# A decoder layer on eight cores: gates and queries first, far tokens last, rotary keys and pairs of heads in column halves, attention pipelined by one head

## The chip, the cores and the metric

The kernel runs on the eight cores of one Trainium2 chip, with no communication between them. Each core has a matrix engine (TensorE, PE in the tables, its weight loads PEld), a vector engine (VectorE, DVE), a scalar engine (ScalarE, ACT), GpSimd (POOL) and a queue engine (SyncE, SP) that issues the transfers here. Each engine works through its own instructions in the order written, and waits for semaphores of the others. The metric is the device time of the slowest core in microseconds.

## The reference

One step of one decoder layer in float32, for a prompt of 1024 tokens and 8 samples of 8 tokens each:

```python
m, ... = token_mixer(rms_norm(x, g_pre_mix), ...); x = x + rms_norm(m, g_post_mix)
xa = cross_attend(rms_norm(x, g_pre_x), mem_k, mem_v, p); x = x + rms_norm(xa, g_post_x)
f, ... = conv_glu_ffn(rms_norm(x, g_pre_ffn), ...); x = x + rms_norm(f, g_post_ffn)
# token_mixer
q_a, c_raw, pe_raw, glu_a, glu_b = split(h @ w_in, [384, 256, 32, 512, 512])
q = rms_norm(q_a, g_q_a) @ w_q_b          # 8 heads of 64 + 32 (rotary)
c_new = rms_norm(c_raw, g_kv_a); pe_new = rope(pe_raw)    # latent and rotary key of each token
attn = softmax over latent keys, values expanded with w_uv
u = glu_a * sigmoid(glu_b); cv = silu(layer_norm(causal depthwise conv(u), width 31))
out = concat([attn, cv]) @ w_out
```

The outputs are the two results, the new latents and rotary keys, the convolution states and the keys and values of the 256 memory tokens.

## The kernel before

Each core owns 128 prompt tokens and one sample (8 tokens). Features lie on the 128 partitions, tokens along the free dimension. "Near" tokens (168: 32 of history, 128 own, 8 of the sample) need everything; the other 864 prompt tokens ("far") need only their latent and rotary key, which all cores compute for all tokens. All large weights are cut into units of 128 x 1024 (512 KB) that one queue (SP) brings in one order into a ring of 7 slots; a slot is refilled once the last matmul that reads it has ended. Each 128 x 128 float32 block is one LDWEIGHTS and one MATMUL in the source, and two of each in the trace.

The stages, with the names that the trace shows:

- Units 0 to 7 are the convolution's gates and values (`glu`), 8 to 10 the compressed queries (`qa`), 11 and 12 the latent (`key0`, `key1`), 13 the rotary key (`key2`, whose 128 columns hold the 32 features four times over: three straight, one with its halves swapped). The `key` matmuls go over three chunks of tokens, 432 + 432 far and 168 near (L322). The first far chunk of `key0` follows the arrival of the far tiles.
- The root mean squares are sums by a matmul with ones (`total`, L282), a square root on ScalarE (L711) and a reciprocal on VectorE (L968). The latent is scaled by the far tokens' factor when it leaves PSUM (`key_in`, L1052), then squared, summed (L1086), and scaled once more.
- The convolution has 31 taps over four tiles of 128 channels. VectorE does two tiles with one instruction a tap (`taps`, L1064, in two pieces of 32 and 30), GpSimd two tiles with a product for each (L1418) and one addition for both (L1422).
- The sample's attention over 2048 past tokens is done on the latents (L446 to L457, L541). The prompt's heads are expanded: keys (`expand_keys`, L398), values (`values`, L468).
- The loop over 8 heads: `scores(hd)` (L494); VectorE adds the mask (L1184) and takes the maximum over the key tiles (L1188); TensorE turns it (`turn_top`, L504), VectorE reduces and spreads it on a diagonal (L1192, L1195), TensorE broadcasts it (`spread_top`, L513); VectorE subtracts (`lower`, L1202), ScalarE exponentiates (L871), and TensorE multiplies with the values of the head before (`attend(hd - 1)`, L521). The value tile of a head has 64 columns of values and 64 of ones, so that the same matmul gives the denominators.
- Between them stands `memory(n)`, one unit of the memory tokens' keys or values in three partial products (L414, L430). Its weights are split into a high part (ScalarE, L835) and a low part (GpSimd, L250), in one pair of buffers: unit n + 1 is split only when the matmuls of unit n have ended.
- Then come the output projection `m` (L273), cross-attention, and the feed-forward part. The change leaves these as they are.

Of the kernel before, what the change touches and what calls it, by code (L numbers as in the profile page):

```python
# [56 lines left out]

UNITS_IN, UNITS_Q, UNITS_KV = 14, HEADS * KQ // 8, 2 * KD
# [26 lines left out]

S_BANKS, TOP_BANK, O_BANK, K_BANKS, MEM_BANK = [0, 1, 2], 3, 4, [5, 6], 7


KU_DVE = KU // 2
TAPS = KU_DVE * CONV_W  # L90
TAPS_FIRST = 32
# [21 lines left out]
def build(nc, A):  # L113
    with ExitStack() as top:
# [12 lines left out]
        early_root = sb("early_root", [P, 1])  # L127
# [6 lines left out]
        mix = sb("mix", [P, KD, MAIN])  # L134
        mem_k, mem_v = sb("mem_k", [P, KD, N_MEM]), sb("mem_v", [P, 2, D_MODEL])
# [5 lines left out]
        with ExitStack() as mixer:  # L141
# [11 lines left out]
            new_mask, tap_part = mx("new_mask", [DEC_S, R]), mx("tap_part", [P, KU - KU_DVE, NEAR])  # L153
            with ExitStack() as front:
# [6 lines left out]
                key_part = far_sq[:, :, :].rearrange("p a c -> p (a c)")[:, 0:ALL]  # L161

            causal, kh = mx("causal", [P, KEY_TILES, QUERIES]), mx("kh", [P, 4, SEQ])
            v = mx("v", [P, KEY_TILES, HEADS // 2, 3 * VH])
            s = mx("s", [P, 2, KEY_TILES, QUERIES])
# [8 lines left out]
            v_flat = v[:, :, :, :].rearrange("p a b c -> p (a b c)")  # L174
# [3 lines left out]
            q_part = s[:, :, :, :].rearrange("p a t q -> p (a t q)")[:, 0:6 * MAIN].rearrange("p (a n c) -> p a n c", a=2, c=MAIN)  # L178
# [75 lines left out]
        def _(pe):  # L254
# [55 lines left out]
            key_banks = [[0, 1, 2], [3, 7, 4], [5, 0, 1]]  # L310
            for j, n in enumerate(C_UNITS + [PE_UNIT]):
                w = weights(n)

                for i in [2, 0, 1] if j == 0 else range(len(CHUNKS)):
                    at, width = CHUNKS[i]
                    name = f"key{j}_{i}"
                    fill(name, key_banks[j][i])
                    for k in range(KD):
                        if j == i == 0:
                            pe.wait_ge(sem("h_far"), k + 1)  # L320
                        src = far[:, k, at:at + width] if i < 2 else h[:, k, :]
                        mm = nc.tensor.matmul(acc(name, 0, width), w[:, k, :], src, start=k == 0, stop=k == KD - 1)  # L322
                    mm.then_inc(full(name), 1)
                    if (j, i) == (0, 0):

                        pe.wait_ge(sem("far_summed"), KD - 1)
                        for half in range(2):
                            far_at, far_w = CHUNKS[half]
                            total(f"far_total{half}", 4 + half, [far_sum[:, far_at:far_at + far_w]], far_w)
                        pe.wait_ge(sem("qa_squared"), KQ)  # L330
                        total("qa_total", 6, [q_sq[:, q_k, :] for q_k in range(KQ)], MAIN)
                    if (j, i) == (2, 0):

                        pe.wait_ge(sem("c_summed"), 1)
                        for part_of, (c_at, c_w) in enumerate(CHUNKS):
                            total(f"c_total{part_of}", [2, 3, 7][part_of], [c_sq[:, 0, c_at:c_at + c_w]], c_w)
                        pe.wait_ge(sem("mem_summed"), 3)
                        total("mem_total", 4, [mem_sq[:, 0, :]], N_MEM)
                last_of_unit[n] = name


            pe.wait_ge(sem("qn_made"), KQ)
            for t in range(3):
                name = f"q{t}"
                fill(name, 5 + t)
                for hd in range(3 * t, min(3 * t + 3, HEADS)):
                    for k in range(KQ):
                        n, b = divmod(hd * KQ + k, KD)
                        mm = nc.tensor.matmul(acc(name, hd % 3 * MAIN, MAIN), weights(Q_AT + n)[:, b, :], qn[:, k, :],  # L349
                                              start=k == 0, stop=k == KQ - 1)  # L350
                        last_of_unit[Q_AT + n] = name
                mm.then_inc(full(name), 1)


            def turn_past(n):

                name = f"past{n}"
                fill(name, n % 4)
# [8 lines left out]
            for n in range(PER_ROW // 2 + 1):  # L367
                turn_past(n)

# [33 lines left out]

            def memory(n, bank=MEM_BANK, between=None):

                hi, lo, _ = w_parts(n)
                pe.wait_ge(sem("w_lo_made"), n + 1)
                if n < KD:  # L410
                    fill(f"mem{n}", bank)
                    for k in range(KD):
                        for j, (w, of) in enumerate(((hi, mem_hi), (hi, mem_lo), (lo, mem_hi))):
                            mm = nc.tensor.matmul(acc(f"mem{n}", 0, N_MEM), w[:, k * P:(k + 1) * P], of[:, k, :],  # L414
                                                  start=k == j == 0, stop=(k, j) == (KD - 1, 2))
                    mm.then_inc(full(f"mem{n}"), 1)
                    return
                pair, half = divmod(n - KD, 2)
                name, width = f"mem_v{pair}", 2 * P


# [50 lines left out]
            for t in range(4):  # L472
                values(t)
# [1225 lines left out]
```

## Time and profile before

Three runs took 449.95, 448.62 and 449.54 us, median 449.54.

| | us |
|---|---|
| median of three runs | 449.54 |
| the profiled execution: span of the slowest core (core 5) | 461.2 |
| the profiled execution: span of core 0 | 445.3 |
| TensorE busy on core 5 | 437.6 (95%) |
| VectorE busy on core 5 | 252.5 (55%) |
| ScalarE busy on core 5 | 132.6 (29%) |
| GpSimd busy on core 5 | 134.6 (29%) |

The execution that was profiled has no time of its own beside these spans. Six of its cores were granted a mean clock of 0.91 to 0.92 and span 457.8 to 461.2 us; cores 0 and 1 had 0.98 and span 445.3 and 443.8 us, a little under the timed runs. So the rows below are those of core 0 where nothing else is said. A busy TensorE means that some matmul was under way, not that it ran at its peak.

### The profile page before, as it was taken

The numbers are of one execution on the slowest core, as the hardware profiler recorded it, in microseconds if no ns is written. First come the engines' busy times: TensorE is split into PE (matmuls) and PEld (weight loads), VectorE is DVE, ScalarE is ACT, GpSimd is POOL, SyncE is SP. The second block draws the span as 40 slices with busy tenths as digits, with TensorE's granted clock in tenths as the row PEclk, the third lists the DMA queues.
The fourth block names the chain that finished last, engine by engine and source line by source line (L and its number), as shares of the span: only waits on it lengthen the run. The fifth ranks groups of instructions, "written<-read, shape, count | busy, mean of one in ns | idle before, by whom it ended". The sixth has DMA issues, their size and how long they took to land.

```text
span 461.2 us, 7500 instructions; the slowest of 8 cores (443.8 to 461.2 us)
## 1 busy us (share of the span) xinstructions
PE 437.6 (95%) x3001; PEld 391.3 (85%) x3001; DVE 252.5 (55%) x491; ACT 132.6 (29%) x275; POOL 134.6 (29%) x150
## 2 busy tenths in 40 slices
PE   7989996999989999999979999999999999999993
PEld 6877563798737979788969999999999999999993
DVE  2473898899965246576762353551557655540003
ACT  2433301056424032444343612413331111110120
POOL 1200899999994104233220210001010000000011
PEclk9999999888888678888878999999999999999998
DMA  7999940290110501111213999215779999996981
GB/s 183 326 330 279 350 153 2 80 282 5 48 45 0 70 1 47 45 47 47 88 50 96 292 330 322 103 50 175 237 239 286 280 282 277 281 288 196 275 271 50
DMA packets 25874, 78.52 MB, mean 170 GB/s; under 512 B 5680, under 2 KB 7760, under 8 KB 25328
## 3 DMA queue, kind: packets, MB, share of 16 engines
q1 hardware_dynamic: 25616, 75.68, 53.7%
q0 software_dynamic: 224, 2.36, 1.6%
q8 instruction: 24, 0.39, 0.4%
q14 instruction: 10, 0.08, 0.1%
HBM read 76.89 MB, written 1.14 MB: 169 GB/s over the span
## 4 chain that ended last, share of the span: by engine, by line
PE 72%; DVE 18%; DMA 5%; ACT 2%; POOL 1%; issue 1%; SPq 0%; DVEq 0%; ACTq 0%
PE ps L273 27%; PE ps L700 9%; DVE cv L1064 6%; PE ps L430 4%; PE ps L398 4%; PE ps L521 4%; PE ps L322 4%; DMA ring<-in_units 4%; PE ps L414 3%; PE ps L494 2%; PE ps L541 2%; PE ps L468 2%; PE ps L619 2%; PE ps L282 2%; PE ps L649 2%; PE ps L349 1%
## 5 line engine op out<-in xcount | busy, mean ns | idle before, releaser
L273 PE MATMUL ps<-h,ring 128*128 128x138 f32 (+2 forms) x976 | 120.2, 284 | 2.5 <-DMA ring<-in_units 2.2
L273 PEld LDWEIGHTS ps<-h,ring 128*128 128x128 f32 x976 | 117.6, 189 | 4.5 <-issue 2.0
L1418 POOL TENSOR_SCALAR tap_part<-u,vecs 128x168 f32<-128x168 f32 x60 | 48.4, 817 | 2.8
L700 PE MATMUL ps<-hid,ring 128*128 128x136 f32 x352 | 40.9, 279 | 0.0
L700 PEld LDWEIGHTS ps<-hid,ring 128*128 128x128 f32 x352 | 40.8, 190 | 0.0
L1462 POOL TENSOR_TENSOR sq<-sq 128x138 f32<-128x138 f32 (+1 forms) x18 | 9.1, 507 | 105.0 <-ACT sq L889 105.0
L250 POOL TENSOR_TENSOR w_lo<-ring,w_hi 128x1024 fp32r<-128x1024 f32 x9 | 21.3, 2371 | 55.9 <-ACT w_hi L835 55.9
L322 PE MATMUL ps<-far,ring 128*128 128x432 f32 x96 | 36.0, 532 | 0.0
L968 DVE RECIPROCAL inv_root<-root 128x138 f32<-128x138 f32 (+1 forms) x4 | 4.1, 1013 | 56.5 <-ACT root L711 56.4
L322 PEld LDWEIGHTS ps<-far,ring 128*128 128x128 f32 x96 | 18.4, 194 | 15.6 <-issue 15.2
L1422 POOL TENSOR_TENSOR cv<-cv,tap_part 128x336 f32<-128x336 f32 x30 | 29.9, 996 | 2.5
L1064 DVE SCALAR_TENSOR_TENSOR cv<-u,vecs,cv 128x168 f32<-128x168 f32 x60 | 27.3, 530 | 0.0
L954 ACT ACTIVATE act_g<-fconv 128x128 f32<-128x128 f32 (+1 forms) x44 | 9.0, 251 | 62.3 <-DVE fconv L1364 62.3
L889 ACT ACTIVATE sq<-ps 128x138 f32<-128x138 f32 (+1 forms) x24 | 6.8, 285 | 53.8 <-PE ps L700 35.2
L1483 POOL COPY last<-g 128x44 f32<-128x44 f32 x1 | 0.2, 222 | 72.0 <-DVE g L1350 72.0
L494 PEld LDWEIGHTS ps<-q,kh 96*128 96x128 f32 x128 | 18.2, 222 | 2.4 <-issue 2.1
L835 ACT ACTIVATE w_hi<-ring 128x1024 fp32r<-128x1024 f32 x16 | 16.9, 1054 | 11.6 <-PE ps L430 7.1
L414 PE MATMUL ps<-mem_hi,w_hi 128*128 128x256 f32 x64 | 20.2, 315 | 0.0
L521 PE MATMUL ps<-s,v 128*128 128x130 f32 x128 | 19.6, 320 | 0.0
L1184 DVE SCALAR_TENSOR_TENSOR s<-ps,causal 128x390 f32<-128x390 f32 (+1 forms) x24 | 11.7, 513 | 14.3 <-PE ps L494 14.3
L414 PE MATMUL ps<-mem_hi,w_lo 128*128 128x256 f32 x64 | 19.4, 303 | 0.0
L414 PE MATMUL ps<-mem_lo,w_hi 128*128 128x256 f32 x64 | 19.4, 303 | 0.0
(250 smaller groups left out, 831.0 us busy)
## 6 DMA issues: line engine op xcount, KB each, us to landing
ring<-in_units SPq DMA_DIRECT2D x122, 512.0 KB, 5.7
far<-in_far_t SPq DMA_DIRECT2D x8, 432.0 KB, 14.5
mem_v<-in_mem_t SPq DMA_DIRECT2D x1, 1024.0 KB
xk_s<-in_cache_k_t SPq DMA_DIRECT2D x1, 1024.0 KB, 9.5
xv_s<-in_cache_v_t SPq DMA_DIRECT2D x1, 1024.0 KB, 12.3
near<-in_near_t SPq DMA_DIRECT2D x4, 168.0 KB, 5.9
causal<-in_causal SPq DMA_DIRECT2D x1, 520.0 KB, 5.5
ring<-in_units SPq DMA_DIRECT2D x2, 256.0 KB, 5.6
```

The source lines that it names most:

```text
L250: engine.tensor_tensor(lo[:, :], ring[:, mem_unit(n) % RING, :], hi[:, :].bitcast(F32), ALU.subtract).then_inc(sem("w_lo_made"), 1)
L273: mm = nc.tensor.matmul(acc(name, 0, width), w[:, k, :], src[:, k, at:at + width], start=k == order[0], stop=k == order[-1])
L322: mm = nc.tensor.matmul(acc(name, 0, width), w[:, k, :], src, start=k == 0, stop=k == KD - 1)
L398: mm = nc.tensor.matmul(acc(name, 0, 512), uk[:, p, l, :], c[:, l, i * 512:(i + 1) * 512], start=l == 0, stop=l == KC - 1)
L414: mm = nc.tensor.matmul(acc(f"mem{n}", 0, N_MEM), w[:, k * P:(k + 1) * P], of[:, k, :], start=k == j == 0, stop=(k, j) == (KD - 1, 2))
L430: mm = nc.tensor.matmul(acc(name, m * width, width), of[:, k, m * P:(m + 1) * P], w[:, i * width:(i + 1) * width], start=k == j == m == 0, ...
L494: mm = nc.tensor.matmul(acc(name, t % 3 * QUERIES, QUERIES), kh[0:96, hd % 4, t * P:(t + 1) * P], q[0:96, hd, 0:QUERIES], start=True, stop ...
L521: mm = nc.tensor.matmul(acc(f"o{hd}", 0, QUERIES), v[:, t, hd // 2, hd % 2 * VH:hd % 2 * VH + P], s[:, hd % 2, t, :], start=t == 0, stop=t ...
L700: mm = nc.tensor.matmul(acc(name, 0, OUT), weights(DOWN_AT + n)[:, b, :], hid[:, k, :], start=k == 0, stop=k == KF - 1)
L1064: nc.vector.scalar_tensor_tensor(to, of, scale, to, ALU.mult, ALU.add).then_inc(sem("tapped"), 1)
L1418: nc.gpsimd.tensor_scalar(tap_part[:, k - KU_DVE, :], of, scale, None, ALU.mult).then_inc(sem("pool_products"), 1)
L1422: nc.gpsimd.tensor_tensor(cv[:, mine, :], cv[:, mine, :], tap_part[:, :, :], ALU.add).then_inc(sem("pool_tapped"), 1)
```

## The change

In words, in the order of the program:

- The far tokens' transfers are moved behind the units of gates, queries and latent, and the query units (14 to 16) ahead of the last four far tiles and of unit 13. The lower half of the `rope` tile gets a part of its own.
- TensorE does the near chunks of both latent units first, then goes over the far tiles as they arrive, with all four (unit, chunk) sums open at once; the heads' queries come after the second far tile.
- The latent isn't scaled by the far tokens' factor any more: it is copied, and the eps inside the second norm is corrected by a matmul with a constant (`eps_ones`) for each chunk (L388 of the new file). The far factor is only needed for the rotary keys, and its two reciprocals move behind the latent's.
- The rotary keys use only 64 of the unit's 128 columns; the two far chunks go to the upper and the lower half of the array's columns, alternating (`rotary_far`).
- Convolution: VectorE does one tile (31 taps in two sums, even and odd, and one addition) in one piece before the sample's maximum; for the other three, ScalarE makes the products (3 a tap) and GpSimd adds them (one addition of 504 columns a tap). ScalarE's products stand between its other instructions, one to three taps at a time.
- `memory(0)`, the memory's norm and its splits are moved ahead of the sample's attention.
- Attention: the scores of head hd + 1 are computed ahead of `spread_top(hd)`; the heads are multiplied with their values in pairs, one in each half of the columns, with 64 columns each and no ones; GpSimd (for the last head VectorE) sums the exponentiated tiles, and two 64-column matmuls with ones give the denominators (`total_keys`). The buffers of `s` are four instead of two.

The core of the diff:

```diff
-KU_DVE = KU // 2
+KU_DVE = 1
...
+            def rotary_far(k):
+                for i, rows in ((0, UPPER), (1, LOWER)):
                     at, width = CHUNKS[i]
+                    mm = nc.tensor.matmul(acc(f"key2_{i}", 0, width, rows), weights(PE_UNIT)[:, k, 64:128],
+                                          far[:, k, at:at + width], start=k == 0, stop=k == KD - 1)
...
+            for k in range(KD // 2):
+                rotary_far(k)
+            pe.wait_ge(sem("c_summed"), 1)
...
-            def attend(hd):
-                pe.wait_ge(sem("exped"), hd + 1)
...
+            def attend(pair):
+                pe.wait_ge(sem("exped"), 2 * pair + 2)
...
                 for t in range(KEY_TILES):
+                    for j, rows in enumerate(sides):
+                        hd = 2 * pair + j
+                        nc.tensor.matmul(acc(name, 0, QUERIES, rows), v[:, t, hd * VH:(hd + 1) * VH], s[:, hd % 4, t, :],
+                                         start=t == 0, stop=t == KEY_TILES - 1)
...
             for hd in range(HEADS):
-                scores(hd)
+                if hd + 1 < HEADS:
+                    scores(hd + 1)
+                spread_top(hd)
                 memory(MEM_EARLY + hd)
+                if hd % 2 == 0 and hd >= 2:
+                    attend(hd // 2 - 1)
+                if hd + 1 < HEADS:
+                    turn_top(hd + 1)
+                if hd % 2 == 0 and hd >= 2:
+                    total_keys(hd // 2 - 1)
...
+            memory(MEM_EARLY + HEADS)
+            attend(HEADS // 2 - 1)
+            total_keys(HEADS // 2 - 1)
...
+            def products(first, n=1):
+                for w in range(first, first + n):
+                    if w >= 3:
+                        act.wait_ge(sem("pool_tapped"), w - 2)
+                    for k in range(KU_DVE, KU):
+                        to = cv[:, k, :] if w == 0 else tap_part[:, w % 2, k - KU_DVE, :]
+                        nc.scalar.activation(to, u[:, k, w:w + NEAR], ACT.Identity, bias=vec("b_dw", k) if w == 0 else 0.0,
+                                             scale=vec("w_dw", k * CONV_W + w)).then_inc(sem("tap_products"), 1)
...
+            for hd in range(HEADS):
+                split_lo(pool, hd + 2)
+                if hd < HEADS - 1:
+                    sum_keys(hd)
```

On TensorE, between the compressed queries and the turned past (`far` are the far tiles, `h` the near ones, `far_sum` and `c_sq` sums of squares), the program before has:

```order
L322 MATMUL ps<-far,ring 128x432 x24
L322 MATMUL ps<-h,ring 128x168 x8
L322 MATMUL ps<-far,ring 128x432 x8
L282 MATMUL ps<-c_sq,ones 128x432 x2
L282 MATMUL ps<-c_sq,ones 128x168
L282 MATMUL ps<-mem_k,ones 128x256
L322 MATMUL ps<-far,ring 128x432 x8
L322 MATMUL ps<-h,ring 128x168 x8
L349 MATMUL ps<-qn,ring 128x138 x24
L362 MATMUL ps<-ident,past 128x128 x32
```

and the changed one:

```order
L347 MATMUL ps<-qn,ring 128x138 x24
L323 MATMUL ps<-far,ring 128x432 x20
L289 MATMUL ps<-mem_k,ones 128x256
L323 MATMUL ps<-far,ring 128x432 x4
L289 MATMUL ps<-far_sum,ones 128x432 x2
L373 MATMUL ps<-far,ring 64x432 x8
L386 MATMUL ps<-c_sq,ones 128x432
L388 MATMUL ps<-far_sum,pre_rstd 128x432
L386 MATMUL ps<-c_sq,ones 128x432
L388 MATMUL ps<-far_sum,pre_rstd 128x432
L386 MATMUL ps<-c_sq,ones 128x168
L388 MATMUL ps<-sq,pre_rstd 128x168
```

The queries moved from behind the rotary keys to between the far tiles, the rotary keys' blocks are 64 columns wide, and the latent's totals have twice the matmuls.

On VectorE, one head of the loop (`s` are the scores, `top` the maxima) has before:

```order
L1184 SCALAR_TENSOR_TENSOR s<-ps,causal 128x390 x2
L1184 SCALAR_TENSOR_TENSOR s<-ps,causal 128x260
L1188 TENSOR_REDUCE top<-s 128x130
L1192 TENSOR_REDUCE top<-ps 65x2
L1195 TENSOR_TENSOR top_diag<-ident,top 65x130
L1209 RECIPROCAL den_inv<-ps 64x130
L1211 TENSOR_TENSOR mix<-ps,den_inv 64x130
L1202 TENSOR_TENSOR s<-s,ps 128x1040
```

and in the changed kernel, two heads of it:

```order
L1304 SCALAR_TENSOR_TENSOR s<-ps,causal 128x390 x2
L1304 SCALAR_TENSOR_TENSOR s<-ps,causal 128x260
L1308 TENSOR_REDUCE top<-s 128x130
L1325 TENSOR_TENSOR s<-s,ps 128x1040
L1315 TENSOR_REDUCE top<-ps 65x2
L1318 TENSOR_TENSOR top_diag<-ident,top 65x130
L1331 RECIPROCAL den_inv<-ps 128x130
L1333 TENSOR_TENSOR mix<-ps,den_inv 128x130
L1304 SCALAR_TENSOR_TENSOR s<-ps,causal 128x390 x2
L1304 SCALAR_TENSOR_TENSOR s<-ps,causal 128x260
L1308 TENSOR_REDUCE top<-s 128x130
L1325 TENSOR_TENSOR s<-s,ps 128x1040
```

The subtraction (L1325) of a head now stands behind the maximum of the next head and ahead of that head's diagonal, and the reciprocal of the denominators comes once in two heads.

## Rows read from the trace of the kernel before

**Rows 1.** Spans and mean granted clock of two cores.

```profile
core 0: 445.3 us, clock 0.976
core 5: 461.2 us, clock 0.917
```

**Rows 2.** Core 0 by stage: us; PE, PEld, DVE, ACT, POOL busy; clock, DMA share, GB/s.

```profile
15.00:37.00 22.00, 20.49 (x147) 19.66 (x146) 13.92 (x31) 9.44 (x13) 0.00 (x0) 1.00 0.99 327
37.00:77.00 40.00, 35.80 (x123) 20.97 (x122) 33.04 (x53) 9.41 (x12) 29.61 (x34) 0.98 0.61 201
77.00:138.70 61.70, 57.29 (x289) 40.09 (x290) 49.94 (x76) 25.14 (x49) 58.24 (x62) 0.93 0.26 86
138.70:229.50 90.80, 83.60 (x636) 75.35 (x635) 61.41 (x76) 37.36 (x55) 28.27 (x19) 0.96 0.21 50
229.50:437.50 208.00, 207.59 (x1763) 206.16 (x1761) 85.93 (x239) 48.02 (x141) 14.01 (x25) 1.00 0.76 237
```

**Rows 3.** The chain that ended last, core 0: start, duration, what.

```profile
59.63 13.53 DVE cv L1064 x30
...
113.42 12.92 DVE cv L1064 x29
...
138.71 1.79 PE ps L494 x16
...
229.55 15.10 PE ps L273 x128
```

**Rows 4.** What TensorE waited for, core 0: total, times, longest.

```profile
PE ps L282 <- DVE c_sq L1086: 4.2, 1, 4.2
PE ps L513 <- DVE top_diag L1195: 3.6, 3, 2.3
PE ps L504 <- DVE top L1188: 3.2, 3, 1.1
PE ps L476 <- DVE s_top L1164: 2.5, 1, 2.5
```

**Rows 5.** Groups by line and form, core 0, to 260 us: TensorE.

```profile
L322 PE MATMUL ps<-far,ring 128*128 128x432 f32 x96 | 35.9, 531 | 0.0
L521 PE MATMUL ps<-s,v 128*128 128x130 f32 x128 | 17.4, 293 | 0.0
L541 PE MATMUL ps<-ss,past 128*128 128x64 f32 x64 | 7.5, 275 | 0.0
L558 PE MATMUL ps<-o_lat,uv 128*64 128x8 f32 x32 | 1.1, 204 | 0.0
```

**Rows 6.** The same view, the other engines: busy us and mean ns of one.

```profile
L968 DVE RECIPROCAL rstd<-rstd 128x432 f32<-128x432 f32 x2 | 5.7, 2848 | 2.7 <-ACT rstd L711 2.7
L1188 DVE TENSOR_REDUCE top<-s 128x130 f32<-128x1040 f32 x8 | 16.8, 2105 | 1.1
L250 POOL TENSOR_TENSOR w_lo<-ring,w_hi 128x1024 fp32r<-128x1024 f32 x9 | 21.1, 2347 | 40.8 <-ACT w_hi L835 40.8
L835 ACT ACTIVATE w_hi<-ring 128x1024 fp32r<-128x1024 f32 x12 | 12.6, 1052 | 1.6 <-PE ps L430 1.5
L820 ACT ACTIVATE mem_k<-ps 128x256 f32<-128x256 f32 x8 | 3.1, 384 | 16.3 <-PE ps L414 16.3
L730 ACT ACTIVATE gates<-gates 128x168 f32<-128x168 f32 x4 | 1.4, 343 | 6.1 <-DVE gates L1006 6.1
L1422 POOL TENSOR_TENSOR cv<-cv,tap_part 128x336 f32<-128x336 f32 x30 | 28.8, 959 | 2.5
L1445 POOL TENSOR_TENSOR cv<-cv,past 128x672 f32<-128x672 f32 x1 | 1.6, 1642 | 2.5 <-ACT past L874 2.5
L1141 DVE SCALAR_TENSOR_TENSOR mem_v<-mem_v,vecs,mem_rstd 128x256 f32<-128x256 f32 x8 | 4.8, 672 | 0.0
```

**Rows 7.** Busy time of core 5 in two stretches; columns as in rows 2.

```profile
100.00:150.00 50.00, 48.30 (x237) 34.79 (x236) 39.84 (x63) 24.88 (x47) 41.91 (x45) 0.81 0.14 45
260.00:410.00 150.00, 149.85 (x1271) 148.79 (x1270) 79.75 (x221) 34.08 (x99) 7.52 (x12) 1.00 0.78 242
```

More of the change, by code:

```diff
@@ L342, in _ @@
[L342 to L352, printed above, removed]
+            key_banks = [[0, 1, 4], [2, 3, 5], [0, 1, 2]]
@@ new lines, in latent_unit @@
+            def latent_unit(j, i, k):
+                at, width = CHUNKS[i]
+                src = far[:, k, at:at + width] if i < 2 else h[:, k, :]
+                mm = nc.tensor.matmul(acc(f"key{j}_{i}", 0, width), weights(C_UNITS[0] + j)[:, k, :], src, start=k == 0,
+                                      stop=k == KD - 1)
+                if k == KD - 1:
+                    mm.then_inc(full(f"key{j}_{i}"), 1)
+            for j in range(KC):
+                fill(f"key{j}_2", key_banks[j][2])
+                for k in range(KD):
+                    latent_unit(j, 2, k)
@@ L368, in _ @@
                 turn_past(n)
+            pe.wait_ge(sem("mem_lo_made"), 2)
+            for n in range(MEM_EARLY):
+                memory(n)
             pe.wait_ge(sem("c_made"), KC)
@@ L402, in _ @@
             expand_keys(0, q_latent)
[L404 to L419, printed above, removed]
[L422 to L433 removed]
+            expand_keys(1)
             for n in range(PER_ROW // 2 + 1):
@@ new lines, in _ @@
+            for t in range(4):
+                values(t)
+            pe.wait_ge(sem("s_top1_found"), 1)
+            fill("s_top", TOP_BANK)
+            nc.tensor.transpose(acc("s_top", 0, P, slice(0, R)), s_top1[:, :], ident[:, :]).then_inc(full("s_top"), 1)
+            scores(0)
+            values(4)
+            pe.wait_ge(sem("s_diag_made"), 1)
+            fill("s_tops", TOP_BANK)
+            nc.tensor.matmul(acc("s_tops", 0, R), ones[0:R, :], s_diag[:, :], start=True, stop=True).then_inc(full("s_tops"), 1)
@@ new lines, in _ @@
+            gate(0)
+            gate(1)
+            far_square(0)
+            gate(2)
+            far_square(1)
+            gate(3)
+            for k in range(KQ):
+                q_square(k)
+            far_square(2)
+            sqrt(root[:, :], "qa_total", MAIN, Q_LORA)
+            far_square(3)
+            products(0)
+            far_square(4)
+            copy_query(0)
+            far_square(5)
+            products(1)
+            copy_query(1)
+            copy_query(2)
+            far_square(6)
@@ new lines, in _ @@
+            for l in range(KC):
+                key_in(l, 2)
+            far_gain(3)
+            far_gain(4)
+            dve.wait_ge(sem("rope_in"), 32)
+            turn_query(0)
+            far_gain(5)
+            turn_query(1)
+            turn_query(2)
+            far_gain(6)
+            far_gain(7)
+            reciprocal(mem_rstd[:, :], mem_rstd[:, :], "mem_total", "mem_rstd_made")
+            dve.wait_ge(sem("mem_rstd_made"), 1)
+            dve.wait_ge(sem("mem_squared"), 1)
+            mem_scale(0)
```

712 lines of the change are left out of this document (387 added, 325 removed).

## The prediction

> **What bounds the kernel now.** I read the spans of the cores first, then busy time by stage, then TensorE's waits and the chain, last the groups of instructions. Core 5 spans 461.2 us at a mean granted clock of 0.917, core 0 445.3 us at 0.976 [rows 1]. The timed runs (median 449.54) lie 4.2 us above core 0's span, so I work on core 0 and add its change to the median. A difference under 0.3% (1.3 us) can't be told from no change here.
>
> The stages [rows 2] say where time is to be had. From 229.5 us on TensorE is busy 207.59 of 208.00 us at clock 1.00, and the change doesn't touch that part. Before it, from 15.0 to 229.5 us (214.5 us), TensorE is busy 20.49 + 35.80 + 57.29 + 83.60 = 197.2 us and idle 17.3. In the same stages the mean clock is 1.00, 0.98, 0.93 and 0.96, which costs 0.8 + 4.3 + 3.6 = 8.7 us against full clock. So there are 188.5 us of work at full clock, 17.3 of waiting, and 8.7 of slow clock that goes with it, 0.5 us for each us waited. The fall of the clock follows the gaps.
>
> What is waited for is VectorE [rows 4]: the latent's squares (4.2 us in one piece), the diagonals and maxima of the heads (3.6 and 3.2), the sample's maximum (2.5); many smaller waits and pipeline gaps make up the rest. Behind the 4.2 and the 2.5 stand the taps: 13.53 and 12.92 us of the chain [rows 3], in which VectorE does nothing that TensorE needs. From 77.0 to 138.7 us VectorE is busy 49.9 of 61.7.
>
> **Work on TensorE.** Rotary keys: 16 blocks of 432 far columns; 48 such blocks take 35.9 us [rows 5], 0.75 each, so 12.0 us now. If the two halves of the columns run at once, half: -6.0. The totals of the latent get a second matmul each (0.75 + 0.75 + 0.30): +1.8. Attention: 8 heads x 8 key tiles of 130 columns; eight of this width take 1.79 us in the chain [rows 3], so 14.3 us (17.4 as busy time with slow clock and overlap [rows 5]). The same count of blocks, each half as wide, in pairs: -7.2. Denominators: 8 matmuls of 0.22, in pairs: +0.9. Net -10.5 us if the halves overlap, +3.6 if they don't (the 1.8 of the latent and 1.8 of denominators).
>
> Do they overlap? The trace of before has no long pair. Its nearest row is the sample's output (L558) [rows 5]: 32 halves of matmuls with 64-column weights in 1.1 us, 34 ns each, against 7.5 us / 64 = 117 ns with 128-column weights (L541). A weight load of half the columns that took half the time would give 59 ns; 34 is nearer to two running at once. But its moving side is 8 columns wide, so it shows the loads and not the streams. The bounds are a saving of half and of nothing; I take half. The same row speaks against a cost of changing between full and half width: 0.0 us idle ahead of it.
>
> The Trainium skill (TensorEngine Tiling, Key Properties) says that a change of tiling mode drains the array. By that each of some 14 changes would wait for matmuls under way; the row just named shows no such gap on either side, and the sum goes by the row.
>
> **Waits that remain or are new.** I walked the changed order from 15 us on, with the durations of the rows, and found these where an engine is late. Durations without a group of their own are estimates to 0.1 or 0.2 from instructions of like width in rows 5 and 6.
>
> (a) After the last far tile TensorE needs the two banks that VectorE frees by copying the latent. VectorE stands at the memory's norm ahead of it: root about 0.9, a product of ScalarE in front of it about 1, reciprocal 1.75, four scalings of 0.6 (8 in 4.8 [rows 6]), two copies 1.2: 7.2 us from `mem_total`. TensorE has one far tile (2.9) and two totals (1.5) meanwhile. Wait about 2.4 us at 71 us.
>
> (b) Then the first half of the rotary keys (2.9 us) against two copies, four scalings and the addition of squares (1.2 + 2.4 + 1.25): wait 1.9.
>
> (c) `memory(0)` takes the bank of the last turned past tile. ScalarE frees it after a root, one split (1.05), five taps' products (3 x 0.34 each [rows 6]), two copies of queries and nine of the past (0.6 each): some 13.5 us, against 9.7 on TensorE. Wait 3.8 at 92 us. VectorE's reciprocals (2 x 2.85 and 1.15 [rows 6]), latent scaling 3.3 and split 1.2 end inside it.
>
> (d) Between `memory(n)` and `memory(n + 1)` lie the copy (0.38), the high part (1.05), the low part on GpSimd (2.35) and handing on (0.2): 4.0 us [rows 6]. In the new loop TensorE has only 2.5 us (turn, scores, spread) between units 6 and 7, and nothing between 8 and 9: waits 1.3 and 3.8, with 0.4 for a maximum once. The other heads have attention or expanded keys in between.
>
> Together 13.6 us. Hidden: the sample's maximum. VectorE loses 29 of its 60 taps (13 us) and reaches it at about 122 us, TensorE's fourth value tile ends at 124; if the cover of 2 us is gone each us late is one lost. Hidden: VectorE in the loop, 1.5 + 2.1 + 1.2 + 0.4 + 0.9 and 1.2 for each pair, 6.7 us a head, against 7.5 or more on TensorE; the one-head pipeline takes the maxima and diagonals (3.6 + 3.2) off the path. Hidden: transfers. The units come 1.6 us apart at 327 GB/s [rows 2] and a unit of gates takes 2.3 us on TensorE; the last far tile is issued once the second `qa` unit's matmuls end, near 36 us, and is needed at 66. What is queued behind them on SP (unit 13, identity, memory tokens) lands by about 50 and is needed at 59.
>
> GpSimd: an addition of 504 columns lies between 0.96 (336) and 1.64 (672) [rows 6], I take 1.3; the 30 of them end long before 110 us if ScalarE kept ahead, so ScalarE's order sets the taps. ScalarE gets 93 products of 0.34, 32 us; it is busy 25 of 61.7 us in that stage, and they stand between what TensorE needs, which is in (a) and (c).
>
> **The sum.** Work 188.5 - 10.5 = 178.0, waits 13.6, slow clock 0.5 x 13.6 = 6.8: 198.4 instead of 214.5, so -16.1 us. Core 0's span becomes 429.2, the median 433.4. I forecast 433.5 us, with 427 to 440 as its own range.
>
> **Rivals.**
> 1. The halves don't run at once, so that part of the change doesn't do what it says: +14.1 us of TensorE work, of which the second half of the rotary keys (3.0) falls into wait (c), and 1 into the others: 443.5. For it: no row shows two long streams. Against it: the 34 ns.
> 2. The walk is too dark: the waits (a) to (c) come out at half, and with them the clock: 4 + 2 = 6 us less, 427. For it: GpSimd's pace was taken cautiously. Against it: each wait is a sum over three engines.
> 3. Slow clock on every core. In rows 7 core 5 is at 0.81, between the two levels of 1.2 and 2.4 GHz, from 100 to 150 us while TensorE is busy 48.3 of 50 us. Core 0, which has gaps there, isn't. If filling the gaps puts all cores there: core 5 needs 15.9 us more than core 0 in all [rows 1], and 433.5 + 15.9 = 449.4, no change. Against it: from 260 to 410 us core 5 is busy 149.85 of 150 us at 1.00 [rows 7]. The Trainium skill (TensorE: Matmul & The Clock Gate, Part 1) has a limiter that holds a die at 13/16 of the clock once three cores run dense matmuls. By that rule the gaps filled here would be paid back; the 0.81 agrees, the 150 us at 1.00 don't.
> 4. Slower: ScalarE's queue. A product for tap w waits for GpSimd's addition w - 2, and behind it stand copies of keys and values, the sample's exponential, and with it the first head's split. With additions of d us GpSimd ends at about 60 + 30 d; ScalarE wants the last products at 140, so it decides above d = 2.7, and each 0.1 more costs 3 us. For it: the two engines wait for each other at each tap, and no row of before has that. At d = 3.4 it costs 20 us: 454. Against it: 672 columns took 1.64 with VectorE and ScalarE at work.
> 5. The waits double, as chains over four engines may: +13.6 us and clock, 20 in all: 453; half of that is likelier, 443.
>
> **How the numbers follow.** Forecast 0.48; rival 1 0.20; rival 2 0.12; rival 3 0.08; rival 4 0.05; rival 5 0.07. Eight in ten: 424 to 447, down past rival 2 and up past rival 1, leaving out 3, 4 and the far part of 5. Faster by over 0.3% is the forecast, rivals 1 and 2, half of 3 and most of 5: 0.88. Same 0.06, slower 0.06.
>
> **What would show it.** Right: TensorE idle between 15 us and the output projection under 15 us on an undisturbed core, the projection starting near 213 us; pairs of `attend` of 16 blocks in about 1.8 us and not 3.6; a wait for `key_in`'s banks and for the added squares near 75 us, one for a past tile's copy near 92, and one for `w_lo` ahead of the last memory unit. Wrong: ScalarE busy without a break with TensorE waiting on it for keys or values; rotary blocks at 0.75 us each; clock under 0.9 on cores 0 and 1 between 80 and 210 us; a wait for the sample's maximum of more than 2 us.

## The result, and the profile after

The changed kernel takes 452.95 us (median of 4 runs, 451.40 to 454.06) against 449.53 for the kernel before (4 runs, 448.62 to 449.95) on the same chip: ratio 1.0073, 95% interval 1.0053 to 1.0093. It is slower by 0.7%, where 433.5 us was forecast and faster given 0.88. Some runs of a kernel take several per cent longer, with less granted clock on one die or both; such slow runs are left out of every time and ratio here except those of the last three kernels. The profiled execution took 451.40 us; its page is that of core 0, the longest of eight (449.2 us).

Core 0 by stage; the columns are those of [rows 2]. The output projection starts at 233.5 us, before at 229.5, forecast near 213:

```profile
15.00:37.00 22.00, 22.00 (x165) 22.00 (x165) 9.67 (x28) 8.80 (x14) 2.10 (x2) 1.00 1.00 311
37.00:77.00 40.00, 35.47 (x137) 21.95 (x135) 20.57 (x32) 15.81 (x34) 13.10 (x9) 0.96 0.63 211
77.00:139.70 62.70, 56.04 (x285) 37.19 (x286) 49.80 (x75) 46.93 (x107) 29.93 (x20) 0.97 0.26 84
139.70:233.50 93.80, 83.17 (x628) 74.00 (x625) 55.45 (x67) 39.04 (x64) 48.80 (x41) 0.85 0.16 49
233.50:441.50 208.00, 207.70 (x1765) 206.44 (x1764) 85.86 (x239) 48.00 (x141) 14.04 (x25) 1.00 0.76 237
```

Read it as the prediction read [rows 2]. From 15 us to the projection there are 218.5 us. TensorE is busy 196.7, idle 21.8; the slow clock costs 0.04 x 40 + 0.03 x 62.7 + 0.15 x 93.8 = 17.6 us; the work at full clock is 179.1. Forecast were 178.0 of work, 13.6 of waits and 6.8 of slow clock. So the work came out, and the other two terms did not. The row that carries the loss is the fourth, the loop over the heads: clock 0.85, and 10.6 us idle. The part behind the projection is as long as before.

What TensorE waited for, core 0 (total, times, longest), against [rows 4]:

```profile
PE ps L537 <- DVE s L1325: 5.6, 4, 1.9
PE ps L289 <- POOL mem_k L1534: 4.3, 1, 4.3
PE ps L439 <- DVE mix L1197: 4.1, 2, 3.5
PE ps L427 <- POOL w_lo L257: 3.6, 1, 3.6
PE ps L306 <- DMA ring<-in_units: 2.1, 1, 2.1
PE ps L546 <- DVE top_diag L1318: 1.3, 1, 1.3
PE ps L373 <- DVE c L1161: 1.2, 1, 1.2
```

The 2.1 us of L306 lie ahead of 15 us, outside the stages above; two shorter waits (0.9 us ahead of `memory(0)`, 0.6 us for the added squares) make up the rest of the 21.8. Two groups of the halves, the rotary keys' far blocks and the heads' products (busy us and mean ns of one, idle time ahead of them):

```profile
L373 PE MATMUL ps<-far,ring 128*64 128x432 f32 x32 | 6.2, 531 | 1.2 <-DVE c L1161 1.2
L558 PE MATMUL ps<-s,v 128*64 128x130 f32 x128 | 8.0, 277 | 0.0
```

The first line of the waits is new. L537 is `turn_top`, and it waits not for the maximum but for `s` of L1325, VectorE's `lower` of the head before. Nothing in the data joins the two: they share PSUM bank 3. The timeline of both engines at the first turn (start, duration, instruction, idle before) shows the order:

```profile
143.22 2.10 DVE L1308 TENSOR_REDUCE top<-s 128x130 f32<-128x1040 f32 x1
145.24 1.22 DVE L1325 TENSOR_TENSOR s<-s,ps 128x1040 f32<-128x1040 f32 x1
147.05 0.42 DVE L1315 TENSOR_REDUCE top<-ps 65x2 f32<-65x256 f32 x1 [0.59 <-PE ps L537]
```
```profile
146.60 0.40 PE L537 MATMUL ps<-ident,top 128*65 128x128 f32 x2 [1.40 <-DVE s L1325]
146.85 5.35 PE L581 MATMUL ps<-ss,past 128*128 128x64 f32 x32
152.74 7.09 PE L581 MATMUL ps<-ss,past 128*128 128x64 f32 x32
```

The maximum is there at 145.3. TensorE may overwrite bank 3 only when `lower` has read the spread maximum out of it, 1.2 us later. What follows costs more: the sample's attention, two sets of 32 matmuls that took 3.68 and 3.79 us in the kernel before, takes 5.35 us (the clock falls within it) and 7.09 us (all of it at half clock). The clock of this core in four stretches of the loop, then of core 1, which has the same waits (last columns clock, DMA share, GB/s):

```profile
139.70:150.00 10.30, 8.77 (x70) 8.41 (x68) 9.21 (x10) 9.72 (x21) 7.37 (x7) 0.93 0.01 3
150.00:160.00 10.00, 10.00 (x46) 9.65 (x46) 0.41 (x1) 0.00 (x0) 5.60 (x6) 0.50 0.30 80
160.00:170.00 10.00, 9.60 (x51) 8.76 (x52) 6.38 (x9) 1.73 (x3) 0.32 (x1) 0.72 0.00 0
170.00:180.00 10.00, 10.00 (x106) 8.19 (x106) 4.89 (x6) 4.28 (x8) 4.44 (x4) 1.00 0.17 54
```
```profile
142.80:203.00 60.20, 55.61 (x459) 47.91 (x457) 41.73 (x50) 26.66 (x46) 35.34 (x31) 0.97 0.19 50
203.00:213.00 10.00, 8.37 (x45) 8.27 (x45) 8.60 (x10) 3.47 (x4) 4.78 (x4) 0.66 0.17 52
213.00:230.70 17.70, 12.81 (x126) 11.61 (x125) 6.60 (x8) 8.98 (x15) 8.75 (x6) 0.90 0.20 60
```

From 150 to 160 us TensorE is busy 10 of 10 us at 1.2 GHz, right behind a wait of 1.40 us. Core 1 went through the same place at full clock and fell later. The wait of 1.4 us stands there on all eight cores (here core 7), and behind it the clock differs (cores 0 and 7):

```profile
148.07 0.41 PE L537 MATMUL ps<-ident,top 128*65 128x128 f32 x2 [1.41 <-DVE s L1325]
```
```profile
152.00:164.00 12.00, 12.00 (x54) 11.53 (x55) 1.61 (x4) 0.00 (x0) 3.68 (x4) 0.50 0.25 67
152.00:164.00 12.00, 11.10 (x85) 10.17 (x86) 6.34 (x9) 2.23 (x3) 5.91 (x6) 1.00 0.51 67
```

In this stretch cores 0, 3, 4 and 6 are at 0.50 and the other four at 1.00. Those four span 447.9 to 449.2 us, the others 441.5 to 446.4. So a short wait here doesn't set the clock back each time, it puts it at risk, and the slowest of eight cores sets the time.

### The profile page after: what moved, and what is told of

It is laid out like the page before. It is cut to its first block, busy times and chain, and to the rows that moved or that the text cites. A ratio compares the mean times of both kernels' runs of the same rounds, so it can differ in the third digit from the quotient of the medians.

```text
span 449.2 us, 7594 instructions; the slowest of 8 cores (441.5 to 449.2 us)
## 1 busy us (share of the span) xinstructions
PE 415.9 (93%) x3023; PEld 371.5 (83%) x3023; DVE 228.1 (51%) x458; ACT 162.0 (36%) x364; POOL 113.7 (25%) x108
## 3 DMA queue, kind: packets, MB, share of 16 engines
q0 software_dynamic: 224, 2.36, 1.5%
## 4 chain that ended last, share of the span: by engine, by line
PE 71%; DVE 14%; DMA 6%; ACT 4%; POOL 2%; issue 1%; SPq 1%; DVEq 0%; POOLq 0%; ACTq 0%
PE ps L280 31%; PE ps L771 9%; PE ps L427 6%; DMA far<-in_far_t 4%; PE ps L478 3%; PE ps L514 3%; PE ps L411 3%; PE ps L581 3%; PE ps L527 3%; DVE top L1308 2%; DMA ring<-in_units 2%; PE ps L558 2%; PE ps L690 2%; PE ps L499 2%; PE ps L720 2%; DVE c_root L1074 1%
## 5 line engine op out<-in xcount | busy, mean ns | idle before, releaser
L280 PE MATMUL ps<-h,ring 128*128 128x138 f32 (+2 forms) x976 | 118.7, 283 | 0.2
L1550 POOL TENSOR_TENSOR cv<-cv,tap_part 128x504 f32<-128x504 f32 x30 | 42.8, 1428 | 63.5 <-ACT tap_part L830 62.6
L1605 POOL TENSOR_TENSOR sq<-sq 128x138 f32<-128x138 f32 (+1 forms) x18 | 9.2, 508 | 102.1 <-ACT sq L995 102.1
L830 ACT ACTIVATE tap_part<-u,vecs 128x168 f32<-128x168 f32 x90 | 32.1, 427 | 6.8 <-POOL cv L1550 6.8
L323 PE MATMUL ps<-far,ring 128*128 128x432 f32 x64 | 24.8, 546 | 0.0
L427 PE MATMUL ps<-w_hi,mem_hi 128*128 128x256 f32 x64 | 19.6, 307 | 3.6 <-POOL w_lo L257 3.6
L323 PEld LDWEIGHTS ps<-far,ring 128*128 128x128 f32 x64 | 12.7, 200 | 10.8 <-issue 10.3
L411 PE MATMUL ps<-mem_hi,w_hi 128*128 128x256 f32 x64 | 19.3, 302 | 0.9 <-ACT v L837 0.9
L427 PE MATMUL ps<-w_hi,mem_lo 128*128 128x256 f32 x64 | 18.8, 293 | 0.0
L427 PE MATMUL ps<-w_lo,mem_hi 128*128 128x256 f32 x64 | 18.7, 292 | 0.0
L411 PE MATMUL ps<-mem_lo,w_hi 128*128 128x256 f32 x64 | 18.5, 289 | 0.0
L527 PE MATMUL ps<-q,kh 96*128 96x130 f32 x128 | 18.5, 305 | 0.0
L411 PE MATMUL ps<-mem_hi,w_lo 128*128 128x256 f32 x64 | 18.4, 287 | 0.0
## 6 DMA issues: line engine op xcount, KB each, us to landing
far<-in_far_t SPq DMA_DIRECT2D x8, 432.0 KB, 18.3
```

The source lines that it names most:

```text
L280: mm = nc.tensor.matmul(acc(name, 0, width), w[:, k, :], src[:, k, at:at + width], start=k == order[0], stop=k == order[-1])
L323: mm = nc.tensor.matmul(acc(f"key{j}_{i}", 0, width), weights(C_UNITS[0] + j)[:, k, :], src, start=k == 0, stop=k == KD - 1)
L427: mm = nc.tensor.matmul(acc(name, m * width, width), of[:, k, m * P:(m + 1) * P], w[:, i * width:(i + 1) * width], start=k == j == m == 0, ...
L527: mm = nc.tensor.matmul(acc(name, t % 3 * QUERIES, QUERIES), kh[0:96, hd % 4, t * P:(t + 1) * P], q[0:96, hd, 0:QUERIES], start=True, stop ...
L830: nc.scalar.activation(to, u[:, k, w:w + NEAR], ACT.Identity, bias=vec("b_dw", k) if w == 0 else 0.0, scale=vec("w_dw", k * CONV_W + w)).t ...
L1550: nc.gpsimd.tensor_tensor(cv[:, SHARED, :], cv[:, SHARED, :], tap_part[:, w % 2, :, :], ALU.add).then_inc(sem("pool_tapped"), 1)
```

## The experiments

Each kernel ran beside the kernel before on the same chip. That one took 449.51 us on a first chip (gathers, spread maximum's bank, past's banks, front alone) and 449.42 us on a second (filled waits, last products, halves in turn, four edits), and ratios are to it. The last three kernels ran on a third chip. The changed kernel's 1.0073 was taken on an occasion of its own, and differences to it carry both intervals. My first theories: T1, the front lost time to transfers; T2, the shared bank holds the loop; T3, banks 0 to 2 hold the past's tiles; T4, the slow clock is answered by TensorE's waits. The rival to T4 is a clock that follows the load.

**The gathers after the last far tile.**

```diff
             pool.wait_ge(sem("rows_ready"), 1)
+            pool.wait_ge(sem("far_in7"), 16)
             for to, rows in ((past, A.cache_c), (past_rope, A.cache_pe)):
```

> The changed kernel with one wait added: GpSimd issues the two indirect gathers of the past only once the last far tile (far_in7) has landed; nothing else differs. Theory T1 (the front lost its gain to transfers): the gather, 2.4 MB issued at 32.6 us, shares the 16 DMA engines with far tiles 4 to 7, which are issued at 32.7 us and land 18 us later, so ScalarE's far square waits until 50.5 us and everything behind it on ScalarE, the memory norm's square and the total that TensorE waits 4.3 us for at 70 us, is late. With the gather behind them the square of far tile 4 should start near 45 us, the 4.3 us wait should fall to under 1.5 us, and the kernel to 449 to 451 us (the changed one: 452.9). Rival: the far tiles are late because of what lies ahead of them in SyncE's own queue; then the square starts at 50 us as before, the wait stays near 4.3 us and the time within 1 us of 452.9. The loop over the heads should be as it was by both (93.8 us from 139.7 to 233.5).

Measured: ratio 0.9974 (0.9939 to 1.0008), 448.7 us, 1.0% under the changed kernel and a little more than expected. ScalarE's square of far tile 4, in the changed kernel (core 0) and here (core 6):

```profile
50.54 0.92 ACT L796 ACTIVATE far_sq<-far 128x864 f32<-128x864 f32 x1 [8.63 <-DMA far<-in_far_t]
```
```profile
44.04 0.92 ACT L796 ACTIVATE far_sq<-far 128x864 f32<-128x864 f32 x1 [1.89 <-DMA far<-in_far_t]
```

The square starts 6.5 us earlier, and the 4.3 us in front of the memory's norm are gone from the waits of core 6, where a wait for VectorE's copy of the latent (L373) of 2.8 stands instead of 1.2. T1 holds. SP's queue order alone doesn't say when a transfer lands: GpSimd's 2.36 MB were issued at 32.55 us, beside the far tiles at 32.69. The Trainium skill (DMA: Bandwidth & Descriptors, Queues, rings and completion order) says that each DMA engine takes packets in turn from the queues that have work; the two rows agree with it.

**A bank of its own for the spread maximum.**

```diff
                 name = f"tops{hd}"
-                fill(name, TOP_BANK)
+                fill(name, K_BANKS[1])
```

> The changed kernel with one bank number changed: the spread maximum of a head (tops) goes to PSUM bank 6, not to bank 3, which the turned maximum of the next head (top) also uses. Theory T2 (a shared bank puts VectorE's subtraction on the path): TensorE can turn the maximum of head hd+1 only once VectorE has subtracted that of head hd, which stands behind find_top(hd+1) on VectorE; with banks of their own the waits for s (5.6 us over the loop) go, find_top and lower no longer stand in one chain of 7.7 us a head, and the loop over the heads falls from 93.8 us by 4 to 8 us, the kernel to 445 to 449 us. Rival T2b: VectorE's own work (some 7 us a head) and not the bank sets the pace; the wait moves from turn_top to the next row's, TensorE's idle time in the loop falls by less than 1.5 us and the time stays above 451.5 us. Rival T4: the slow clock of the loop (0.85 granted) is a matter of its own and takes back what the wait gives.

Measured: ratio 0.9818 (0.9792 to 0.9844), 441.7 us. One number in the code gives 2.5% of the whole, more than my own 445 to 449 us. The loop of core 3, the longest:

```profile
142.20:222.00 79.80, 72.17 (x628) 64.11 (x626) 56.92 (x67) 39.11 (x64) 48.83 (x41) 0.98 0.23 57
```

Against the fourth row of the changed kernel the loop is 14.0 us shorter with the same 628 matmuls. Idle time fell by 3.0 (10.6 to 7.6), busy time by 11.0 (83.17 to 72.17): the clock, not the waiting, was most of the loss on core 0. From 152 to 164 us all eight cores of this run are at 1.00. T2 is shown.

**Other banks for the past's tiles.**

```diff
-                fill(name, [3, 6, 7, 0, 1, 2][n % 6])
+                fill(name, [3, 6, 7, 4, 5][n % 5])
```

> The changed kernel with one list of banks changed: the past's tiles are turned in banks 3, 6, 7, 4, 5 in turn, not 3, 6, 7, 0, 1, 2, so that none waits for banks 0 to 2, which hold the rotary key halves until VectorE has moved them at 94.5 to 97 us. Theory T3: the 4.1 us that TensorE idles between 93 and 97 us goes, memory(0) starts at 98 to 100 us instead of 102.1, and as ScalarE's and VectorE's products for the conv are not on the path, the kernel gains 2 to 4 us: 449 to 451. Rival: the wait only moves, since VectorE's copy of the key and the memory norm's rounded tokens, which stand behind it on VectorE, end when they did: memory(0) or the unit behind it waits for 2 to 4 us, and the time stays within 1 us of 452.9.

Measured: ratio 0.9977 (0.9947 to 1.0006), 448.0 us, 1.0% under the changed kernel. The 4.1 us of L439 are gone; memory(0) starts at 100.1 and waits for ScalarE's copy (L411 <- L840), 2.3 us where it was 0.9. T3 holds, for two thirds of the wait. That is less than the 1.0% of the time. In this profile only core 3 is at 0.50 from 152 to 164 us, and it spans 445.6 us while the others span 436.8 to 442.2. Whether the edit has a part in that, or one profile of each kernel differs by chance, isn't shown.

**The waits filled with useless matmuls.**

```diff
+                if hd + 1 in FILLERS:      # {1: 10, 2: 7, 4: 14, 6: 14}
+                    fill(f"busy{hd}", K_BANKS[1])
+                    for i in range(FILLERS[hd + 1]):
+                        mm = nc.tensor.matmul(acc(f"busy{hd}", 0, P), ones[:, :], ones[:, :], start=True, stop=True)
...
                 if hd + 1 < HEADS:
                     turn_top(hd + 1)
```

> The changed kernel with work added that nothing needs: ahead of the turned maxima of heads 1, 2, 4 and 6, where TensorE waits 1.4, 0.9, 1.9 and 1.9 us for VectorE, it does 10, 7, 14 and 14 matmuls of 128 columns into bank 6 (some 0.13 us each, 6 us in all); the shared bank 3 stays. Theory T4 (the slow clock of the loop is answered by TensorE's own idle time): the waits are full, the granted clock stays at 1.00 from the loop's start to the wait for w_lo, and the loop takes 83 to 86 us on every core instead of 88 to 94: 444 to 448 us, faster than the changed kernel with 6 us more work in it. Rival: the slow clock follows the load of the die, not the idle time; then it is there as before or more, and the time is 452 us or above. If the waits hold more than their own length (VectorE behind), the filler adds to them: 456 or above.

Measured: ratio 0.9969 (0.9956 to 0.9982), 448.0 us: 1.0% faster than the changed kernel with 45 matmuls more. Core 4, the loop up to the wait for `w_lo` and behind it:

```profile
141.40:221.00 79.60, 74.95 (x657) 67.84 (x655) 57.10 (x65) 35.62 (x56) 48.45 (x41) 1.00 0.20 51
221.00:229.20 8.20, 7.70 (x60) 7.35 (x60) 1.73 (x3) 3.67 (x10) 0.44 (x1) 0.62 0.20 66
```

The clock is at 1.00 for 79.6 us and falls where the one unfilled long wait (3.6 us) stands. All eight cores are at 0.99 or 1.00 in these 79.6 us. The load was higher and the clock better, so the rival falls. T4 is shown, as far as one program can show it. The loop took 87.8 us on this core, more than the 83 to 86 expected: filling saves the clock but not the waits. The Trainium skill (TensorE: Matmul & The Clock Gate, A second HAM failure mode: psum-queue depth-cycling) describes a kernel whose short idle times between groups of matmuls, one PSUM bank after another, let the clock go back and forth; this pair of runs agrees.

**The last pair's products ahead of the last memory unit.**

```diff
-            memory(MEM_EARLY + HEADS)
             attend(HEADS // 2 - 1)
+            memory(MEM_EARLY + HEADS)
             total_keys(HEADS // 2 - 1)
```

> The changed kernel with two lines of TensorE's program exchanged: the last pair's value products stand ahead of the last memory unit, not behind it. The wait of 3.6 us for the low part of the last weights then has 1.9 us of products beside it, unless these wait for the last exponent in their turn; the loop falls by 1 to 2 us, and by 1 more if the clock falls for a shorter time behind the shorter wait: 450 to 452 us. Rival: the last exponent comes later than the low part, the products wait, and the time stays within 0.7 us of 452.9.

Measured: ratio 1.0015 (0.9994 to 1.0037), 450.3 us, 0.6% under the changed kernel, within the 450 to 452 expected. The 3.6 us for `w_lo` became 2.1 us for the last exponent:

```profile
PE ps L558 <- ACT s L973: 2.1, 1, 2.1
```

**The halves one after the other.**

```diff
-                for t in range(KEY_TILES):
-                    for j, rows in enumerate(sides):
+                for j, rows in enumerate(sides):
+                    for t in range(KEY_TILES):
```

> The changed kernel with the value products of a pair of heads in another order: all 8 key tiles of the lower column half, then all 8 of the upper half, instead of the two halves in turn. If two 64-column halves run at once only when they stand next to each other, a pair takes 3.5 to 3.9 us instead of 1.93, three pairs on the path plus the last one: 6 to 7.5 us more, the loop near 100 us on core 0 and the time 458 to 462. If halves do not overlap at all and 64 columns are cheap for another reason, a pair takes 1.93 us here too and the time stays within 1 us of 452.9.

Measured: ratio 1.0148 (1.0127 to 1.0169), 455.9 us, under the 458 to 462 expected. One pair of heads in the timeline, changed kernel and this one:

```profile
178.55 2.00 PE L558 MATMUL ps<-s,v 128*64 128x130 f32 x32
```
```profile
180.48 3.39 PE L558 MATMUL ps<-s,v 128*64 128x130 f32 x32
```

Same 32 matmuls (16 blocks, two records each), 2.00 against 3.39 us, both at a granted clock of 1.00: two 64-column halves run at once when they alternate, and one behind the other when they don't. The times of four pairs (1.4 us each, 5.6) came out as 2.9 us, less than I expected; part of it lay beside waits.

**The new front with the old loop.**

```diff
-            turn_top(0)
             for hd in range(HEADS):
-                if hd + 1 < HEADS:
-                    scores(hd + 1)
-                spread_top(hd)
+                scores(hd)
                 memory(MEM_EARLY + hd)
...
+                turn_top(hd)
```

> The changed kernel's front (gates and queries first, far tokens last, rotary keys in halves, ScalarE's conv products) with the head loop of the kernel before: scores, maximum, spread and exponent of a head in turn, each head's 16 value products over 128 columns with the ones beside the values, no halves and no key sums on GpSimd. Theory (the loop lost what the front gained): in the profiles the front is 4.2 us shorter on core 0 and the loop over the heads 8.2 us longer, so this one should run at 445 to 446.5 us, faster than both, with the loop near 86 us and the output projection starting near 225.5 us. Rival: the loop's length follows from the front, by the work that the new front leaves to it (conv taps that end later on GpSimd, the low parts of the weights) or by a slower clock after a denser front; then the loop takes 90 us or more here too and the time is 449 us or above.

Measured: ratio 0.9993 (0.9976 to 1.0010). My 445 to 446.5 missed: the front by itself gives nothing that can be measured. The 4.2 us by which I had read the front of core 0 as shorter were not on every core: memory(0) starts at 102.1, 105.3 and 102.6 us on cores 0 to 2 of the changed kernel, at 105.8 on core 5 here, and the slowest core counts. The loop, 81.1 us on core 2 here, holds one memory unit less than that of the bank version (79.8), so the new loop is the shorter by some 4 us once its bank is free.

**Four edits together** (the gathers, both banks, the last products).

> The changed kernel with four edits together: the gathers after the last far tile, the spread maximum in bank 6, the past's tiles in banks 3, 6, 7, 4, 5, and the last pair's value products ahead of the last memory unit of the loop, so that the wait for w_lo has something beside it. Each takes away a wait of its own, so the gains should add: from 441.7 us with the bank alone, 2 to 3 for the gathers, 1 to 3 for the past's banks, 2 to 3 for w_lo with the slow clock behind it: 433 to 437 us. If the slow clock is a matter of the chip's load and not of waits, the denser program gets more of it on some cores and the gains do not add: 439 us or more, with one or two cores at a clock under 0.96 and a span 6 to 8 us above the rest.

Measured: ratio 0.9574 (0.9556 to 0.9592), 429.98 us (428.77 to 431.05), faster than both kernels. It is below the 433 to 437 expected. By the ratios the four alone give 1.0, 2.5, 1.0 and 0.6%, together 5.1; measured 5.0. The gains add, and in the profiled execution no core had less than 0.979. Core 4, the longest (426.6 us):

```profile
15.00:37.00 22.00, 22.00 (x164) 22.00 (x164) 9.38 (x28) 8.61 (x14) 0.00 (x0) 1.00 0.99 309
37.00:77.00 40.00, 37.19 (x153) 22.88 (x153) 26.27 (x41) 20.28 (x42) 15.09 (x11) 0.96 0.64 212
77.00:132.80 55.80, 53.39 (x274) 36.03 (x271) 42.84 (x66) 41.87 (x99) 31.46 (x20) 0.96 0.30 95
132.80:210.80 78.00, 72.10 (x628) 64.17 (x626) 56.48 (x67) 39.45 (x66) 49.60 (x41) 0.98 0.24 59
210.80:418.00 207.20, 207.05 (x1761) 205.99 (x1760) 85.86 (x239) 48.05 (x141) 14.01 (x25) 1.00 0.76 238
```

By the same sum: idle 11.1 us, slow clock 1.6 + 2.2 + 1.6 = 5.4, work 179.3, projection at 210.8.

**`lower` ahead of the next `find_top`; alone, with the four edits; and the four edits with ScalarE's copies first.** The first two have this edit in VectorE's loop:

```diff
+                lower(hd)
                 if hd + 1 < HEADS:
                     find_top(hd + 1)
-                lower(hd)
```

The third moves `products(9 + n // 3)` out from between the copies of the past, to `products(9, 4)` behind the keys' copy.

> The changed kernel with VectorE's order changed in the loop over the heads and no bank: the subtraction of head hd (lower) stands ahead of find_top(hd+1), not behind it. Theory T2 once more (it is the place of the subtraction on VectorE behind find_top that holds the shared bank 3): the bank then comes free some 3.5 us earlier and TensorE's turn of the next maximum no longer waits for it, as with a bank of its own, so the loop should take 80 to 83 us and the kernel 441.5 to 446 us. Rival: find_top(hd+1) now stands 1.2 us later on VectorE, with a wait for the spread maximum ahead of it, and TensorE waits for the next maximum instead: 447 us or more.

> The version with the four edits (430.0 us) with the subtraction of head hd ahead of find_top(hd+1) on VectorE as well. With the bank apart the subtraction holds nobody up any more; ahead of find_top it only delays the next maximum by its 1.2 us, and brings the last exponent, for which the last pair's products wait 2.1 us, no earlier than VectorE's chain allows. Expected: 429 to 432 us, no gain over 430.0 by more than 1 us. If the exponent of each head is what the loop waits for, 426 to 428.

> The version with the four edits (430.0 us) with ScalarE's order changed: the conv products 9, 10 and 11 (some 1.05 us each time), which stand between its copies of the past's turned tiles, come behind them, together with product 12. TensorE waits 2.4 us for the copy of a past tile ahead of memory(0) at 94 us; the wait should fall to under 0.5 us: 427 to 429 us. Rival: GpSimd, which adds these products, or the copies of the keys behind them on ScalarE take it back later: within 1 us of 430.0.

These ran on another chip, which granted less clock to every kernel (0.87 to 0.92 for the one before, 481.99 us), so no ratio with an interval exists and their times stand only beside each other and that one: 490.7, 483.4 and 475.6 us. What they do to the waits can be read all the same. The first, on core 1:

```profile
PE ps L537 <- DVE top L1308: 7.6, 4, 1.9
```

The wait for the bank is gone and one for the maximum, longer by 2.0 us than the 5.6, stands in its place: the rival held. The loop takes 91.1 us on that core at a clock of 0.91, where core 1 of the changed kernel had 87.9 us at 0.92, so my 80 to 83 us missed. With the bank shared, either order of the two instructions on VectorE makes TensorE wait. With the four edits, so with a bank of its own, the second kernel still waits up to 7.6 us for the maximum where 1.3 stood: what removes the wait is the second bank with `find_top` first. That is more than the 1.2 us I had counted, and the kernel is 7.8 us slower than the third, which differs from it in ScalarE's order too. In the third the wait ahead of memory(0) fell from 2.4 to 0.7 us, and one of 2.6 to 3.9 us for the sample's maximum came up (L604 <- L1280). Whether it beats 429.98 us at full clock is left open, as the four edits weren't run on that chip.

## Why the prediction was wrong

- **Work, -10.5 us at full clock: right.** 188.5 became 179.1 (forecast 178.0), and 179.3 in the version with four edits. The assumption on which it hung, that halves run at once, was shown by a pair of heads in 2.00 us instead of 3.39; the rotary keys' 16 far blocks took 6.2 us, forecast 6.0. No drain between full and half width shows at L558, whose group has 0.0 us idle ahead of it.
- **"Hidden: VectorE in the loop": this step failed, and it carries the largest part of the miss.** The prediction put it at nothing. It set 6.7 us of VectorE's busy time a head against 7.5 on TensorE and never asked which bank each result goes to. In the walk `turn_top(hd + 1)` waited for the maximum only. `fill(name, TOP_BANK)` in both functions, with `lower` behind `find_top` on VectorE, is a wait that the sum lacks. Priced by one bank number: 2.5%, some 11 us.
- **"Hidden: transfers": failed.** The 36 us for the last far tile's issue were near (the last four are issued from 32.7 us on), but the landing was taken from a queue of SP's alone. GpSimd's gathers, which the change moves from 45.3 to 32.6 us, ran beside them. They cost some 4.5 us by the run that holds them back. [Rows 2] showed the DMA engines full to 37 us; the far tiles landed 18.3 us after their issue.
- **Waits (a) to (d), 13.6 us: the places held only in part.** (d) was right in kind and size: `w_lo` 3.6 us, forecast 3.8. (c) was looked for at memory(0)'s bank; it stood at the past's first tiles, whose banks VectorE's rotary keys hold, with 3.5 + 0.6, and 0.9 at memory(0). (a), the banks that the copies of the latent free (L373), was 1.2 us for 2.4. (b), the added squares (L386), was 0.6 for 1.9. The 1.3 us of (d) between units 6 and 7 isn't among the waits. The 4.3 us ahead of the memory's total and the 5.6 us for the bank are waits that the walk didn't have. In all 21.8 idle for 13.6.
- **Slow clock, 0.5 us for each us waited: right as a mechanism, wrong as a rate.** The rate was 17.6 / 21.8 = 0.8 in the changed kernel, and 5.4 / 11.1 = 0.5 in the version with four edits. It isn't a rate that holds for each wait: behind the same wait of 1.4 us four cores ran on at 1.00 and four were at 0.50 from 152 to 164 us. The bank's edit took away 3.0 us of idle time and 11.0 us of busy time in the loop, with the clock at 0.98 instead of 0.85.
- **The rivals.** The nearest to what happened is 5, waits that double (453, given 0.07 with the 443 taken as the likelier); its number is right but its reason, chains over four engines, names neither the bank nor the gathers. Rival 4 (454) has the number and not the mechanism: GpSimd's additions took 1.43 us (42.8 us for 30), under the 2.7 from which it decides, and ScalarE waited 6.8 us for them in all. Rival 3 is out on this chip by the filled waits; on the chip of the last three kernels all cores had 0.85 to 0.90 from 250 to 450 us, so there it isn't excluded. Rival 1 (443.5) is out by the pair in 2.00 us. Rival 2 wanted fewer waits, and there were more.
- With two premises mended (bank and gathers) and the places of (c) and (d) eased, the kernel ran at 430.0 us. That the forecast of 433.5 is near is no support for its sum: two of the waits it kept are gone in that version.

## What to carry to other kernels

When work is pipelined by one step, list for each PSUM bank (or any buffer) who fills it next and which instruction of the reader sets it free, and look what now stands ahead of that reader in its queue: a bank shared by two steps ties them together as hard as data does. When a transfer is moved, ask what every other queue issues in the same stretch. And a wait inside a dense loop may cost much more than its length, as the clock may fall behind it: in sum 0.8 us more for each us waited on core 0 here, but with one wait of 1.4 us followed by more than 12 us at half clock on four cores and by full clock on the other four. If a wait can't be removed, its cost can be tested by filling it with matmuls.

## What the runs showed of the hardware

- A kernel with 45 more matmuls ran 1.0% faster. Its clock stayed at 1.00 (79.6 us in a row) where it had fallen to 0.50 and 0.72.
- Two halves of the array's columns ran at once when their matmuls alternated (2.00 us) and one after the other when they didn't (3.39 us).
- The same waits gave different clocks on different cores of one run: 0.50 from 150 to 160 us on core 0, while core 1 held 0.97 until 203 us.
- The two chips differ by more than the change does: the kernel before took 449.42 us on one and 481.99 us on another, with granted clocks of 0.87 to 0.92 there.
